# Far phase of layer 1: the square of the decay on ScalarE and one pair of tiles later; the output and gate weights of layer 0 loaded block by block

## The chip, the cores and the metric

One Trainium2 chip, all 8 cores, one launch. Each core works on its own share, with no talk between cores: core 2b takes batch b in forward order, core 2b+1 the same batch reversed (so that every core can run the same program, with forward and backward weights exchanged), and each writes one half of the output columns. The metric is the device time of the slowest core, in microseconds (us).

## The reference, cut to what matters

Two layers, 1024 channels, 8192 latent tokens (a grid of 128 rows by 64 columns) and 256 context tokens per batch. Both layers norm their input, modulate it by a vector made from `c`, mix, project, norm again and add to the stream.

```python
for i in range(2):
    mod = silu(c) @ ada_w[i] + ada_b[i]             # shift, scale, gate
    h = rms_norm(x, norm_pre[i]) * (1 + scl) + sh
    # layer 0: gated linear attention, forward and backward
    q, k, v, g, lr_f, lr_b = split(h @ w_in)
    S = diag(exp(log_gate)) S + k^T v ; o = q S     # chunked scan
    y = (rms_norm(o_f + o_b, norm_w) * silu(g)) @ w_out
    # layer 1: RG-LRU over the grid read column by column
    z, g = split(h @ w_in); z = conv4(z) + conv_b
    r, i_ = sigmoid(z @ w_a + b_a), sigmoid(z @ w_x + b_x)   # 5 blocks of 256
    a = exp(-8 r softplus(-lam))
    u = sqrt(1 - a*a) * (i_ * z); h_t = a h_{t-1} + u        # both directions
    y = ((h_f + h_b) * silu(g)) @ w_out
    x = x + gate * rms_norm(y, norm_post[i])
```

## The kernel before

Five stages, each a block of five instruction streams (sync engine SP, GpSimd as POOL, TensorE, ScalarE as ACT, VectorE as DVE), with a barrier between stages. The order on each engine is written out by hand; semaphores alone tie the streams, and an engine stands still at its first unmet wait.

**Setup** (about 0 to 174 us). TensorE multiplies silu(c) by `ada_w`, 12 pieces of 2 MB (`AW`, a ring of three, loaded by SP; 6 pieces per layer). SP issues piece 6 only after the row of piece 5 has been normed (`row_ok ("np", 0, 5)`). POOL meanwhile issues, on its own DMA queue, the input weights of layer 0 (`WQ`, cast to bf16, 24 loads), the scan mask, eight blocks of `gla_w_out` (`WOS`, 512 KB each in fp32) and eight blocks of the gate weights (`WGP`, cast to bf16). DVE multiplies the eight blocks of `WOS` by the norm weight `GN` into `WOUT` (line 276), after piece 5.

**Pass 1 of layer 0** (about 174 to 925 us) walks over one block of 256 context tokens and sixteen blocks of 512 latent tokens from the end: norm, transposes by DMA (`HT`), projections, decays, the backward state `SF`, and stores of q, k, v, h and state. In block i, DVE runs: `LR` (line 670), two norms of block i+1 (line 629, which wait for POOL's `rs` of line 411), four scans (line 618) with state updates between them, two more norms, the products q and k with the decays (line 657) around the modulation `mod` (line 641). POOL runs `rstd(i+1, 0)`, `state16` of the first chunk, `rstd(i+1, 1)`, and `state16` of the other three. `KK`, two buffers, holds transposed keys for the state.

**Pass 2 of layer 0** (about 925 to 1690 us) reads these back, 66 chunks of 128 tokens, and uses `WGP` (line 865) and `WOUT` (line 903).

**Far phase of layer 1** (about 1690 to 2640 us) runs the scan that comes from the far half of the grid. The work unit is a pair of 128-channel tiles: 5 pairs (p) in each of 17 blocks (i; block 0 is the context with 256 tokens, the others have 512), so `NU` = 85 units. All five streams loop over a step s, and each stage of the pipeline serves unit s minus a fixed lag:

- lag 0: `zin` (TensorE, line 1197, 8 matmuls per tile), `zput` (ACT, line 1287, PSUM to `ZH` in bf16), halo copies to the neighbouring blocks (POOL, lines 1164 and 1165); for the last 8 blocks (`near(i)`) also `glin` (TensorE, line 1238), tanh (ACT, line 1322) and `SGL` (DVE, line 1385)
- lag 6: `conv` (TensorE, line 1229, 8 matmuls), which waits for the halo `("left", u)` that the copies of step u + 5 make, and for DVE to have emptied its bank; the convolved `ZC` (DVE, line 1376); its bf16 copy (POOL, line 1159)
- lag 7: `gate` (TensorE, line 1211, 8 matmuls), four tanh and two exp (ACT, lines 1300 and 1316), and the square of the decay, `Q = A*A` (POOL, line 1179)
- sqrt(0.25 - 0.25 Q) on ACT, line 1328, in groups: tiles 0 to 3 of block i at the end of step 5i+9, tiles 4 to 9 at the end of step 5i+12; each needs its own activation table, loaded before it and replaced after it
- lag 10: DVE forms the input (lines 1394 and 1399, the first of which waits for the sqrt), scans (line 1410) and carries the last column (line 1414)

DVE also modulates the next block's input, three, three and two tiles at p = 2, 3, 4 (line 1337). In a step DVE's order is ZC of lag 6, modulation, `SGL`, then lag 10.

**Near phase** (about 2640 to 3165 us) scans the other way, adds, projects and stores. There ACT makes the square itself (line 1643).

Of the kernel before, what the change touches and what calls it, by code (L numbers as in the profile page):

```python
# [63 lines left out]
def _build(counts):  # L64
# [86 lines left out]
    GROW = sb(LA, "grow", [3])  # L151
    w_in = sig("w_in", 1, 16)
    c_in = sig("const_in", 8, 16)


    with ExitStack() as st:
        AW = [sb(st, "aw%d" % i, [8, 512]) for i in range(3)]
        WOS = sb(st, "wos", [8, D])
        GN = sb(st, "gn", [2])
# [5 lines left out]
        wo_in = sig("wo_in", 1, 16)  # L165
        wg_in = sig("wg_in", 1, 16)
# [3 lines left out]
        wt_ok = sig("w_ready")  # L170
        mod_ok0 = sig("modt_ready")

        with nc.Block() as block:
# [30 lines left out]
            def _(pool):  # L204
# [6 lines left out]
                pool.memset(MH, -0.5).then_inc(*wt_ok.tick("mh"))  # L211
# [35 lines left out]
            def _(dve):  # L247
                dve.memset(SF, 0.0)
                for li in range(2):
                    for ch in range(6):  # L250
# [11 lines left out]
                        if n == 5:  # L262
# [53 lines left out]
    KK = [sb(LA, "kk%d" % i, [4, 4, 128], BF16) for i in range(2)]  # L316
# [23 lines left out]
    with nc.Block() as block:  # L340
        @block.sync
        def _(sp):
# [24 lines left out]
            for i in range(NBLK + 1):  # L367
                ms = kvs(i - 1)
                if i:
# [3 lines left out]
                    for ci in range(nt - 1, -1, -1):  # L373
                        if ci == nt - 1 and i >= 3:
                            sp.wait_ge(*ps[6].at(("kv", kvs(i - 3)[-1])))
                        sp.dma_start_transpose(out=KK[(i - 1) % 2][:, ci], in_=QK[(i - 1) % 2][:, ci, 3].rearrange("p a b -> p (a b)")
                                               ).then_inc(*kk_in.tick((i - 1, ci)))
# [25 lines left out]
        def _(pool):  # L403
# [20 lines left out]
            for i in range(NBLK + 1):  # L424
                ms = kvs(i - 1)
# [6 lines left out]
                for m in ms[1:]:  # L432
                    state16(m)

        @block.tensor
        def _(pe):
            rel = {}

            def state(m):
# [150 lines left out]
        def _(dve):  # L590
# [73 lines left out]
            for i in range(NBLK):  # L664
                ms = kvs(i - 1)
                dve.wait_ge(*ps[4].at(("lr", i)))
                if i:
# [3 lines left out]
                                  ).then_inc(*lr_ok.tick(i))  # L671
                norm(i + 1, 0)
# [391 lines left out]
    with ExitStack() as st:  # L1064
# [37 lines left out]
        def gbank(u, e):  # L1102
            return 6 if e and not near(min(u + 7, NU - 1) // 5) else 4
# [5 lines left out]
        with nc.Block() as block:  # L1109
            @block.sync  # L1110
            def _(sp):
# [3 lines left out]
                for s in range(NU + 11):  # L1115
# [9 lines left out]
                    u = s - 6  # L1125
# [11 lines left out]
                    u = s - 10  # L1137
# [7 lines left out]
            def _(pool):  # L1145
# [3 lines left out]
                for s in range(NU + 11):  # L1149
                    i, p = s // 5, s % 5  # L1150
                    u = s - 6
# [669 lines left out]
```

## Time and profile before

| | us |
|---|---|
| median of 3 runs (lowest, highest) | 3160.4 (3159.43, 3211.09) |
| the profiled execution, its own time | 3167.0 |
| its span (core 6, the slowest) | 3165.2 |
| span of the fastest core (core 4) | 3122.9 |
| far phase, about | 1690 to 2640 |

Of the span PE is busy 76%, DVE 68%, ACT 56%, POOL 37%. These are averages over five stages with different limits. The profile's times count from the first instruction; a busy PE is not PE at its peak, since matmuls are pipelined.

### The profile page before, as it was taken

Reading aid. Unit: us, or ns where it says so; the run is one execution under the profiler, and the core shown is the slowest. Engines: PE = TensorE matmul, PEld = TensorE weight load, DVE = VectorE, ACT = ScalarE, POOL = GpSimd, SP = SyncE. Lnnn points to the kernel's source line nnn. Section 1 sums busy time; section 2 is a strip of 40 time slices with the busy share of each in tenths; the row PEclk is TensorE's granted clock in tenths of the full one; section 3 lists DMA queues with packets and bytes.
Section 4 is the critical chain, followed back from the end, with each engine's and each line's share of the span. In section 5 each row is a group of like instructions: output and inputs, shape, how many; then the busy total and the mean of one; then the engine's idle time right before and its main releaser. Section 6 shows DMA issues by size and latency. Waiting matters only on the chain. (4 is left out here: it accounts for less than half of the span.)

```text
span 3165.2 us, 43012 instructions; the slowest of 8 cores (3122.9 to 3165.2 us)
## 1 busy us (share of the span) xinstructions
PE 2398.3 (76%) x11064; PEld 1066.7 (34%) x11064; DVE 2166.3 (68%) x2795; ACT 1774.9 (56%) x2960; POOL 1179.5 (37%) x1140
## 2 busy tenths in 40 slices
PE   4769988888859679999886776789999962465655
PEld 0133333333325335555443332234444420122222
DVE  0137877777746446666754687878778793799996
ACT  0035565555535346666553666667677763876771
POOL 2002332322324345555553344432222231255656
PEclk8877889988979889999997998899999985587877
DMA  9745777667669999999983010102445337557664
GB/s 242 219 137 168 214 223 211 203 199 193 190 195 256 193 227 276 288 294 258 287 229 96 14 27 14 27 24 77 160 153 167 140 144 164 171 197 218 227 195 162
DMA packets 477318, 560.40 MB, mean 177 GB/s; under 512 B 301068, under 2 KB 311564, under 8 KB 477076
## 3 DMA queue, kind: packets, MB, share of 16 engines
q1 hardware_dynamic: 463000, 535.90, 58.4%
q0 software_dynamic: 14080, 21.76, 4.4%
q8 instruction: 96, 1.57, 0.2%
q14 instruction: 142, 1.16, 0.1%
HBM read 303.77 MB, written 202.26 MB: 160 GB/s over the span
## 5 line engine op out<-in xcount | busy, mean ns | idle before, releaser
L419 POOL TENSOR_TENSOR sbt<-sf,elb 128x1024 bf16<-128x1024 f32 x65 | 173.4, 2667 | 476.9 <-DVE sf L599 400.3
L903 PE MATMUL ps<-wout,ogt 128*128 128x512 bf16 x1056 | 265.6, 397 | 91.8 <-DMA ogt<-og 50.9
L1197 PE MATMUL ps<-hl,win 128*128 128x512 bf16 (+1 forms) x1360 | 317.1, 378 | 1.7 <-DVE hl L1337 1.7
L482 PE MATMUL ps<-ht,wq 128*128 128x512 bf16 (+1 forms) x1088 | 274.7, 418 | 47.5 <-DVE qk L657 47.5
L1159 POOL CAST zc<-zc 128x1024 bf16<-128x1024 f32 (+1 forms) x85 | 98.7, 1161 | 524.7 <-DVE zc L1376 494.9
L1588 PE MATMUL ps<-wo,hg 128*128 128x512 bf16 x640 | 186.9, 454 | 137.1 <-DVE hg L1690 79.7
L1229 PE MATMUL ps<-zh,diag 128*128 128x512 bf16 (+1 forms) x680 | 181.4, 415 | 126.5 <-POOL zh L1165 113.7
L865 PE MATMUL ps<-wgp,lh 128*128 128x512 bf16 x1056 | 242.6, 383 | 21.8 <-DMA lh<-h_s 21.8
L470 PE MATMUL ps<-wq,ht 128*128 128x512 bf16 x1056 | 251.9, 394 | 0.3 <-DVE qk L657 0.2
L1287 ACT CAST zh<-ps 128x512 bf16<-128x512 f32 (+1 forms) x170 | 97.1, 571 | 258.8 <-PE ps L1197 247.1
L618 DVE TENSOR_TENSOR_SCAN cb<-cm,eb 128x1024 f32<-128x1024 bf16 (+1 forms) x72 | 164.2, 2284 | 103.7 <-ACT eb L534 103.7
L980 ACT ACTIVATE s16f<-sf,elf 128x256 bf16<-128x256 f32 x260 | 110.9, 496 | 199.4 <-DVE sf L1026 198.9
L1410 DVE TENSOR_TENSOR_SCAN hb<-ra,hc,ti 128x512 f32<-128x512 f32 (+1 forms) x170 | 217.6, 1321 | 0.0
L1014 DVE SCALAR_TENSOR_TENSOR ty<-ps,rsy,gpl 128x1024 f32<-128x1024 f32 x66 | 84.7, 1284 | 181.7 <-POOL rsy L835 181.7
L1211 PE MATMUL ps<-zc,wgb 128*128 128x512 bf16 (+1 forms) x680 | 176.2, 377 | 28.0 <-ACT ra L1300 22.5
L523 ACT CAST vv<-ps 128x1024 bf16<-128x1024 f32 x66 | 66.2, 1003 | 231.5 <-PE ps L470 231.5
L1197 PEld LDWEIGHTS ps<-hl,win 128*128 128x128 bf16 x1360 | 135.5, 100 | 158.9 <-issue 13.3
L1179 POOL TENSOR_TENSOR qq<-ra 128x1024 f32<-128x1024 f32 (+1 forms) x85 | 166.4, 1958 | 52.8 <-ACT ra L1316 51.3
L1394 DVE SCALAR_TENSOR_TENSOR ti<-ti,qq 128x1024 f32<-128x1024 f32 (+1 forms) x85 | 118.6, 1396 | 95.5 <-ACT qq L1328 95.5
L482 PEld LDWEIGHTS ps<-ht,wq 128*128 128x128 bf16 x1088 | 114.8, 107 | 199.1 <-issue 125.2
L903 PEld LDWEIGHTS ps<-wout,ogt 128*128 128x128 bf16 x1056 | 102.4, 101 | 215.8 <-issue 127.9
L1557 POOL TENSOR_TENSOR hf<-hf,hbl 128x1024 f32<-128x1024 f32 x40 | 107.0, 2675 | 176.1 <-DVE hc L1717 165.9
(153 smaller groups left out, 5466.5 us busy)
## 6 DMA issues: line engine op xcount, KB each, us to landing
lqk<-qk_s SPq DMA_DIRECT2D x66, 512.0 KB, 6.7
xt<-x SPq DMA_DIRECT2D x64, 512.0 KB, 5.6
qk_s<-qk SPq DMA_DIRECT2D x16, 2048.0 KB, 8.3
lx<-x SPq DMA_DIRECT2D x64, 512.0 KB, 7.5
aw<-ada_w SPq DMA_DIRECT2D x12, 2048.0 KB, 19.6
zc_s<-zc SPq DMA_DIRECT2D x40, 512.0 KB, 2.7
hb_s<-hb SPq DMA_DIRECT2D x40, 512.0 KB, 2.7
zcf<-zc_s SPq DMA_DIRECT2D x40, 512.0 KB, 4.9
```

The source lines that it names most:

```text
L419: pool.tensor_tensor(SBT[m % 2], SF, ELB[:, :, kid(m):kid(m) + 1].broadcast_to([128, 4, 256]), ALU.mult).then_inc(*sb_ok.tick(m))
L470: m = pe.matmul(bank(p + hf), HT[i % 2][:, tt, dc, :], WQ[:, dc, hf * 512:(hf + 1) * 512], start=dc == 0, stop=dc == 7)
L482: m = pe.matmul(bank(p + h2)[:, 0:nt * 128], WQ[:, dc, c0:c0 + 128], HT[i % 2][:, 0:nt, dc, :], start=dc == 0, stop=dc == 7)
L618: m = dve.tensor_tensor_scan(o, CM[:, s], l, 0.0, ALU.mult, ALU.add)
L865: m = pe.matmul(bank(hf), LH[j % RL][:, dc, :], WGP[:, dc, hf * 512:(hf + 1) * 512], start=dc == 0, stop=dc == 7)
L903: m = pe.matmul(bank(2 + hf), OGT[j % 2][:, vc, :], WOUT[:, vc, hf * 512:(hf + 1) * 512], start=vc == 0, stop=vc == 7)
L1179: pool.tensor_tensor(Q[:, 2 * (u % 5):2 * (u % 5) + 2, 0:N], a, a, ALU.mult).then_inc(*aa_ok.tick(u))
L1197: m = pe.matmul(bank(e)[:, 0:N], WIN[:, dc, ct * 128:(ct + 1) * 128], hview(i)[:, dc, :], start=dc == 0, stop=dc == 7)
L1211: m = pe.matmul(bank(b0 + g)[:, 0:N], WGB[g][:, dt, p, e * 128:(e + 1) * 128], tp(ZC16, u, 4)[:, dt, 0:N], start=dt == 0, stop=dt == 1)
L1229: m = pe.matmul(bank(2 + e)[:, 0:N], DIAG[:, ct, j, :], ZH[i % 2][:, ct, j + 1:j + 1 + N], start=j == 0, stop=j == 3)
L1410: dve.tensor_tensor_scan(tp(HB, u, 4)[:, e, 0:N][:, ::-1], A[:, co, 0:N][:, ::-1], TI[:, co, 0:N][:, ::-1], HC[:, 1, co:co + 1], ALU.mult, ...
L1588: m = pe.matmul(bank(b0 + hf), HG[i % 2][:, ct, tt * 128:(tt + 1) * 128], WO[:, ct, hf * 512:(hf + 1) * 512], start=ct == 0, stop=ct == NC ...
```

## The change

Layer 1, far phase. The square of the decay moves from POOL (a product of two fp32 tiles) to ACT (activation Square, behind the two exp of the same unit, with the wait for the older `t_ok` in front of it). Everything from `conv` on comes one step later: conv, ZC and the bf16 copy at lag 7, gate, tanh, exp and square at lag 8, the sqrt groups at steps 5i+10 and 5i+13, DVE's scan at lag 11. The lag-0 work, halo copies among it, and the modulation stay where they are. All loops have one more step.

Layer 0. `WOS` shrinks from eight blocks to one. In pass 1 POOL issues, at the head of iteration i, block i-1 of `gla_w_out` (i = 1 to 8, from i = 2 on after DVE has used the block before), and block i-9 of the gate weights (i = 9 to 16). DVE scales block i-2 in iteration i (i = 2 to 9), between `LR` and the first norm. `KK` has one buffer, and its transposes wait for the state of the block before instead of the one before that.

```diff
@@ setup
         AW = [sb(st, "aw%d" % i, [8, 512]) for i in range(3)]
-        WOS = sb(st, "wos", [8, D])
-        GN = sb(st, "gn", [2])
...
-                for dc in range(8):
-                    r0 = slice(dc * 128, (dc + 1) * 128)
-                    pool.dma_start(out=WOS[:, dc, :], in_=gwout_d[r0, :]).then_inc(*wo_in.tick(dc))
-                for dc in range(8):
-                    r0 = slice(dc * 128, (dc + 1) * 128)
-                    pool.dma_start(out=WGP[:, dc, :], in_=gwin_d[r0, 2048:3072]).then_inc(*wg_in.tick(dc))
                 pool.wait_ge(*w_in.at("cm"))
-                pool.wait_ge(*wg_in.at(7))
...
-                            dve.wait_ge(*c_in.at("gn"))
-                            dve.wait_ge(*wo_in.at(7))
-                            for dc in range(8):
-                                dve.tensor_scalar(WOUT[:, dc, :], WOS[:, dc, :], GN[:, dc % 2:dc % 2 + 1], None, ALU.mult)
@@ pass 1 of layer 0
-    KK = [sb(LA, "kk%d" % i, [4, 4, 128], BF16) for i in range(2)]
+    KK = sb(LA, "kk", [4, 4, 128], BF16)
+    WOS = sb(LA, "wos", [D])
...
-                        if ci == nt - 1 and i >= 3:
-                            sp.wait_ge(*ps[6].at(("kv", kvs(i - 3)[-1])))
+                        if ci == nt - 1 and i >= 2:
+                            sp.wait_ge(*ps[6].at(("kv", kvs(i - 2)[-1])))
...
             for i in range(NBLK + 1):
+                if 1 <= i < 9:
+                    r0 = slice((i - 1) * 128, i * 128)
+                    if i > 1:
+                        pool.wait_ge(*wt_ok.at(("wout", i - 2)))
+                    pool.dma_start(out=WOS, in_=gwout_d[r0, :]).then_inc(*wo_in.tick(i - 1))
+                elif 9 <= i < 17:
+                    r0 = slice((i - 9) * 128, (i - 8) * 128)
+                    pool.dma_start(out=WGP[:, i - 9, :], in_=gwin_d[r0, 2048:3072]).then_inc(*wg_in.tick(i - 9))
                 ms = kvs(i - 1)
                 if i + 1 < NBLK:
                     rstd(i + 1, 0)
...
+            pool.wait_ge(*wg_in.at(7))
...
+                if 2 <= i < 10:
+                    dve.wait_ge(*wo_in.at(i - 2))
+                    dve.tensor_scalar(WOUT[:, i - 2, :], WOS, GN[:, i % 2:i % 2 + 1], None, ALU.mult
+                                      ).then_inc(*wt_ok.tick(("wout", i - 2)))
                 norm(i + 1, 0)
@@ far phase of layer 1
-            return 6 if e and not near(min(u + 7, NU - 1) // 5) else 4
+            return 6 if e and not near(min(u + 8, NU - 1) // 5) else 4
...
-                    u = s - 7
-                    if 0 <= u < NU:
-                        N = width(u // 5)
-                        pool.wait_ge(*ta_ok.at((u, 1, "a")))
-                        if u >= 5:
-                            pool.wait_ge(*t_ok.at((u - 5, "t")))
-                        a = A[:, 2 * (u % 5):2 * (u % 5) + 2, 0:N]
-                        pool.tensor_tensor(Q[:, 2 * (u % 5):2 * (u % 5) + 2, 0:N], a, a, ALU.mult).then_inc(*aa_ok.tick(u))
...
-                for s in range(NU + 8):
-                    if 0 <= s - 6 < NU:
-                        if s == 6:
+                for s in range(NU + 9):
+                    if 0 <= s - 7 < NU:
+                        if s == 7:
                             pe.wait_ge(*diag_ok.at(0))
-                        conv(s - 6, 0)
-                        conv(s - 6, 1)
+                        conv(s - 7, 0)
+                        conv(s - 7, 1)
...
+                        if u >= 5:
+                            act.wait_ge(*t_ok.at((u - 5, "t")))
+                        act.wait_ge(*ta_ok.at((u, 1, "a")))
+                        pr = slice(2 * (u % 5), 2 * (u % 5) + 2)
+                        act.activation(Q[:, pr, 0:width(u // 5)], A[:, pr, 0:width(u // 5)], AF.Square
+                                       ).then_inc(*aa_ok.tick(u))
...
-                    for g, p0, n, last in ((0, 0, 4, 9), (1, 4, 6, 12)):
+                    for g, p0, n, last in ((0, 0, 4, 10), (1, 4, 6, 13)):
```

The other lines of the diff only put 7 for 6, 8 for 7, 11 for 10 and 12 for 11 in the loops of the far phase, and rename the semaphore of a memset.

## Rows read from the trace of the kernel before

**Rows 1.** Windows: length, busy PE, PEld, DVE, ACT, POOL; PE clock, DMA share, GB/s.
```profile
0.00:103.00 103.00, 46.09 (x81) 7.62 (x82) 4.99 (x7) 1.50 (x2) 22.07 (x46) 0.81 0.97 232
925.00:1690.00 765.00, 635.90 (x3692) 340.01 (x3692) 453.22 (x786) 419.19 (x1121) 377.46 (x484) 0.94 1.00 250
1690.00:2200.00 510.00, 398.25 (x1808) 177.25 (x1808) 384.29 (x510) 326.15 (x466) 180.87 (x181) 0.92 0.13 34
2200.00:2640.00 440.00, 360.47 (x1594) 153.20 (x1592) 354.42 (x436) 289.89 (x400) 130.69 (x147) 0.94 0.42 148
```

**Rows 2.** PE in time, setup: start, duration, what, idle before.
```profile
72.27 9.95 PE L231 MATMUL ps<-aw,cv 128*2 128x512 f32 x16 [9.44 <-DMA aw<-ada_w]
...
102.81 8.34 PE L231 MATMUL ps<-aw,cv 128*2 128x512 f32 x16 [3.48 <-DMA aw<-ada_w]
...
124.50 43.77 PE L231 MATMUL ps<-aw,cv 128*2 128x512 f32 x96 [9.69 <-DMA aw<-ada_w]
```

**Rows 3.** DMA queues: packets, MB, share of 16 engines; 0:104, 60:70 and 104:175.
```profile
q0 software_dynamic: 5904, 11.01, 54.1%
...
q0 software_dynamic: 556, 2.02, 61.9%
...
q1 hardware_dynamic: 6248, 12.60, 56.6%
```

**Rows 4.** Pass 1, one block: DVE and POOL in time.
```profile
482.03 0.73 DVE L670 TENSOR_SCALAR lr<-ps,grow 128x512 bf16<-128x512 f32 x1
482.69 1.40 DVE L629 TENSOR_SCALAR xn<-xt,rs 128x1024 bf16<-128x1024 f32 x2
487.59 2.29 DVE L618 TENSOR_TENSOR_SCAN cb<-cm,eb 128x1024 f32<-128x1024 bf16 x1 [3.51 <-ACT eb L534]
...
476.24 0.73 POOL L411 TENSOR_TENSOR rs<-rs,mhalf 128x2 f32<-128x2 f32 x1
```

**Rows 5.** Pass 1: a wait row of the whole stage, and two windows of one block.
```profile
DVE xn L629 <- DMA ht<-xn: 43.3, 23, 3.2
...
484.00:486.00 2.00, 2.00 (x11) 0.89 (x11) 0.09 (x1) 1.66 (x2) 0.00 (x0) 1.00 0.36 73
...
492.00:494.00 2.00, 2.00 (x13) 0.99 (x12) 1.66 (x1) 1.91 (x6) 2.00 (x1) 1.00 1.00 364
```

**Rows 6.** Waits, 1700 to 2200 us: who for whom, us, times, longest.
```profile
PE ps L1229 <- POOL zh L1165: 102.9, 36, 7.7
DVE ti L1394 <- ACT qq L1328: 71.9, 11, 9.3
```

**Rows 7.** PE in time, the conv of single steps, far blocks and then near ones.
```profile
1764.73 3.38 PE L1229 MATMUL ps<-zh,diag 128*128 128x512 bf16 x8 [4.30 <-POOL zh L1165]
...
1955.54 1.89 PE L1229 MATMUL ps<-zh,diag 128*128 128x512 bf16 x8 [1.40 <-POOL zh L1165]
...
1977.73 3.57 PE L1229 MATMUL ps<-zh,diag 128*128 128x512 bf16 x8 [7.65 <-POOL zh L1165]
...
2089.10 3.33 PE L1229 MATMUL ps<-zh,diag 128*128 128x512 bf16 x8 [7.64 <-POOL zh L1165]
...
2145.93 1.89 PE L1229 MATMUL ps<-zh,diag 128*128 128x512 bf16 x8 [1.80 <-POOL zh L1165]
...
2537.84 1.89 PE L1229 MATMUL ps<-zh,diag 128*128 128x512 bf16 x8 [1.50 <-POOL zh L1165]
```

**Rows 8.** Far phase, one far block: ACT, DVE and POOL in time.
```profile
1969.24 1.23 DVE L1394 SCALAR_TENSOR_TENSOR ti<-ti,qq 128x1024 f32<-128x1024 f32 x1 [9.11 <-ACT qq L1328]
...
1974.63 1.41 DVE L1376 SCALAR_TENSOR_TENSOR zc<-zh,cw,ps 128x512 f32<-128x512 bf16 x2
...
1977.66 2.91 DVE L1394 SCALAR_TENSOR_TENSOR ti<-ti,qq 128x1024 f32<-128x1024 f32 x1
...
1977.54 1.95 POOL L1179 TENSOR_TENSOR qq<-ra 128x1024 f32<-128x1024 f32 x1
```

**Rows 9.** The same square on ACT, near phase: count, ns min/median/max, first and last start.
```profile
L1643 ACT ACTIVATE qqf<-raf x45: 629/1057/1061, 2670.4 to 3077.1; 128x1024 f32<-128x1024 f32 x40, 128x512 f32<-128x512 f32 x5
```

More of the change, by code:

```diff
@@ L151, in _build @@
     GROW = sb(LA, "grow", [3])
+    GN = sb(LA, "gn", [2])
     w_in = sig("w_in", 1, 16)
+    wo_in = sig("wo_in", 1, 16)
+    wg_in = sig("wg_in", 1, 16)
+    wt_ok = sig("w_ready")
     c_in = sig("const_in", 8, 16)
@@ L169, in _build @@
         row_ok = sig("row_ready")
-        wt_ok = sig("w_ready")
+        mh_ok = sig("mh_ready")
         mod_ok0 = sig("modt_ready")
@@ L210, in _ @@
                 pool.dma_start(out=CM, in_=cmask_d).then_inc(*w_in.tick("cm"))
[L211 to L217 removed]
+                pool.memset(MH, -0.5).then_inc(*mh_ok.tick("mh"))
                 pool.wait_ge(*w_in.at("cm"))
[L219 removed]
             @block.tensor
@@ L373, in _ @@
                     for ci in range(nt - 1, -1, -1):
-                        if ci == nt - 1 and i >= 3:
-                            sp.wait_ge(*ps[6].at(("kv", kvs(i - 3)[-1])))
-                        sp.dma_start_transpose(out=KK[(i - 1) % 2][:, ci], in_=QK[(i - 1) % 2][:, ci, 3].rearrange("p a b -> p (a b)")
+                        if ci == nt - 1 and i >= 2:
+                            sp.wait_ge(*ps[6].at(("kv", kvs(i - 2)[-1])))
+                        sp.dma_start_transpose(out=KK[:, ci], in_=QK[(i - 1) % 2][:, ci, 3].rearrange("p a b -> p (a b)")
                                                ).then_inc(*kk_in.tick((i - 1, ci)))
@@ L1114, in _ @@
                 sp.dma_start(out=CW, in_=lcwT_d).then_inc(*l_in.tick("cw"))
-                for s in range(NU + 11):
+                for s in range(NU + 12):
                     i, p = s // 5, s % 5
@@ L1148, in _ @@
                 pool.memset(HC, 0.0).then_inc(*halo_ok.tick("hc"))
-                for s in range(NU + 11):
+                for s in range(NU + 12):
                     i, p = s // 5, s % 5
-                    u = s - 6
+                    u = s - 7
                     if 0 <= u < NU:
@@ L1251, in _ @@
                 rel[7] = cc_ok.at(("hbi", 1))
-                for s in range(NU + 8):
-                    if 0 <= s - 6 < NU:
-                        if s == 6:
+                for s in range(NU + 9):
+                    if 0 <= s - 7 < NU:
+                        if s == 7:
                             pe.wait_ge(*diag_ok.at(0))
-                        conv(s - 6, 0)
-                        conv(s - 6, 1)
+                        conv(s - 7, 0)
+                        conv(s - 7, 1)
                     if s < NU:
                         zin(s, 0)
-                    if 0 <= s - 7 < NU:
-                        gate(s - 7, 0)
+                    if 0 <= s - 8 < NU:
+                        gate(s - 8, 0)
                     if s < NU:
                         zin(s, 1)
-                    if 0 <= s - 7 < NU:
-                        gate(s - 7, 1)
+                    if 0 <= s - 8 < NU:
+                        gate(s - 8, 1)
                     if s < NU and near(s // 5):
@@ L1301, in tanhs @@
                                        scale=0.5).then_inc(*ta_ok.tick((u, e, g)))
-                for s in range(NU + 8):
-                    u = s - 7
+                for s in range(NU + 9):
+                    u = s - 8
                     if s < NU:
@@ L1363, in _ @@
                 m.then_inc(*diag_ok.tick(0))
-                for s in range(NU + 11):
+                for s in range(NU + 12):
                     i, p = s // 5, s % 5
-                    u = s - 6
+                    u = s - 7
                     if 0 <= u < NU:
@@ L1386, in _ @@
                                                      ).then_inc(*sgl_ok.tick((s, e)))
-                    u = s - 10
+                    u = s - 11
                     if 0 <= u < NU:
```

8 lines of the change are left out of this document (3 added, 5 removed).

## The prediction, blind

> **What bounds the kernel now.** Read the table of windows by stage first, then, stage by stage, the wait that ends last.
>
> Setup: the 16 DMA engines are busy for a 0.97 share until 103 us [rows 1], and each product of the first six stands idle until its 2 MB piece has landed [rows 2]. The second half (six products in 43.8 us) no longer does, apart from its first. So the first half is set by DMA, and everything on the other queue competes with `ada_w`: POOL's queue takes more than half of the engines' time, 54.1% of 104 us [rows 3].
>
> Pass 1 is no pure DMA stage, but in each block DMA is full for some 25 us (share 1.00 at 492 us against 0.36 at 484), and DVE's norm waits 43.3 us in all for transposes that queue there [rows 5]. Pass 2 is full of DMA throughout (share 1.00) [rows 1]; nothing in it changes.
>
> The far phase has two halves. In the one without `glin` (to about 2110 us) no engine is full: PE 398, DVE 384, ACT 326 of 510 us [rows 1]. Here a loop of latencies rules. The wait rows name its two closing points: PE's conv stands 102.9 us for POOL's halo copy, DVE 71.9 us for the sqrt [rows 6]. One block, with A the step whose end makes the six-tile sqrt (conv at 1955.54): DVE is released 13.7 us later, at 1969.24, having idled 9.1; it reaches the ZC of the next step 5.4 us later, at 1974.63 [rows 8]; POOL copies this ZC and only then the halo, and conv of step C, two after A, starts at 1977.73, 3.1 us after that, having idled 7.65 [rows 7]. Steps C to the next A take the rest. From 1764.73 to 2089.10 there are six such blocks, 54.1 us each [rows 7]. In the half with `glin` a step is nearly all PE (360 of 440 us busy, with the drain in it [rows 1]); a block takes (2537.84 - 2145.93)/7 = 56.0 us and loses about 1.6 us to the halo [rows 7].
>
> **The change part by part.** The sum is made against the profiled execution: 3167.0 us, of which 3165.2 are its span; the median of the three runs, 3160.4, lies 6.6 below it, and I subtract from the median.
>
> 1. Loads that leave the setup. 16 loads of 128 rows go. The stage's POOL queue has 5904 packets from 41 loads, 144 each, so 2304 leave. While they ran, at 60 to 70 us, 556 packets took 61.9% of 160 engine-us: 0.178 us each [rows 3]. 2304 x 0.178 / 16 = 25.6 us of full DMA, the most that can be won. What is late next is PE. Alone, the other queue moved 6248 packets in the 40 us or so in which it ran in the second half, some 155 per us [rows 3]. With POOL's queue empty from about 61 us, piece 3 lands near 65 instead of 72, pieces 4 and 5 by 72 and 79. Piece 3 starts at 65; three products at 7.3 (43.8/6) to 9.95 us each [rows 2] end at 87 to 95; I take 89 for the 111.15 (102.81 + 8.34) of before. Gain 22, from 17 to 27. DVE's eight scalings after piece 5 lay beside the wait for piece 6 (idle 9.69 on PE [rows 2]); they give nothing.
>
> 2. The loads in pass 1. DVE's scaling adds one instruction, some 0.7 us, in eight blocks, between `LR` and the norms. What waits behind it: POOL stands at the head of its iteration for this scaling, and `rstd`, which used to be ready at 477, 5 us ahead of `LR` [rows 4], now comes after it. Counting from the end of `LR` at 482.7: scaling 0.7, issue of the DMA 0.6 (46 instructions of POOL, nearly all of them issues, took 22.07 us in the setup [rows 1], 0.5 each), `rstd` 1.1, two norms 1.4, with the handovers about 4.1 us; the scan started at 487.59, 4.9 after, and DVE had 3.51 us idle there [rows 4]. Covered, by some 0.8 us; an issue of 1.5 us would show. SP's transposes of these norms come later still. Each load is 1.6 us of full DMA (144 x 0.178 / 16). The first eight go out at about 484, where the share is 0.36, and the others some 8 us earlier, ahead of the full stretch [rows 5]. If none of it fits, it pushes the transposes back: 16 x 1.6 = 26; if all does, 0. I take 4, from -3 to 15, nearer the lower end because of the 0.36. The single `KK` costs nothing: the state of the block before is read before the last products of its successor's step, which SP awaits anyway. Pass 2 starts with the weights in place: 0, within 3.
>
> The Trainium skill (SBUF — State Buffer, "A bandwidth-pool intuition that's wrong (but worth ruling out)") says that a DMA issued by GpSimd can't write its descriptors while VectorE runs a 2-port operation, 3.1 us instead of 0.62. By that page, as an estimate, the issue would take 2.5 us more, 1.7 beyond the cover, some 14 us for eight blocks: part 2 would be 18 instead of 4. But at that point DVE itself waits for POOL, so the value stays 4.
>
> 3. The far blocks without `glin`. The Square on ACT has its price in the near phase: 1.06 us, median 1057 ns [rows 9], no table load between it and the exp. It enters the path from A to the sqrt: 13.7 becomes 14.8. DVE's 5.4 stay. The 3.1 us to conv C shrink to 0.8: the halo is made a step earlier, and what is left is DVE emptying the first bank (half of the 1.41 us pair [rows 8]). A to C: 21.0 instead of 22.2. The three steps from C to the next A took 31.9 us. There conv no longer waits for POOL, and DVE sets the pace. DVE's busy time in a block is 54.1 - 9.1 = 45.0 us; in it the square on POOL slows it: 2.91 us for an operation that takes 1.23 without, beside a square of 1.95 [rows 8]. At 1 us for each of five squares 40 us are left, 8.0 a step; with some jitter 8.5, three steps 25.5. New block: 46.5; gain 7.6 x 6 = 46. Lower end of the block: DVE's 40 plus 1.5 left of contention with the bf16 copy, 41.5 (-76 in all). Upper end: ACT. Its busy share before is 326 of 510, 64% [rows 1], so about 34.5 of 54.1, and five squares make it 40 of 46.5; if its bursts (sqrt with two table loads) meet the new pace badly, the block is 51 (-19). I take 46.5, which both loads allow.
>
> The Trainium skill (SBUF — State Buffer, "Who interferes with whom") has a VectorE instruction with two SBUF inputs and a GpSimd one that reads SBUF exclude each other wholly. The row shows 1.7 of 1.95 us lost. By the page a square frees up to 1.95 us of DVE and the remaining copy blocks wholly, which would put the block near 45 to 48, either side of the value taken.
>
> 4. The blocks with `glin`. The halo wait (1.5 to 1.8 us a block [rows 7]) goes; the square moves each of two sqrts back by about 0.4 us, less than its 1.06 since ACT waits there for `glin`, and gate waits for ACT after a sqrt. Net -1.2 x 8 = -10, from -14 to +2.
>
> 5. Ends. One step more: at the head it holds `zin` only, at the tail one more DVE step of about 8 us, while the DVE-bound middle has one step less (-8.5) and the first steps lose their halo waits (4.30 at 1764.73 [rows 7]). Together +1, from -5 to +9.
>
> Sum: -22 + 4 - 46 - 10 + 1 = -73; 3160.4 - 73 = 3087 us. The far phase should end its 950 us after about 895.
>
> **Rivals.**
>
> a) ACT takes the place of POOL. The far block falls to 51 only: 3087 + 27 = 3114. For it: after the change ACT, DVE and the loop have nearly equal periods. Against it: ACT's 64%.
>
> b) The loads hit the full stretch of pass 1, 1.3 to 1.6 us a block: 3087 + 20 = 3107. For it: 43.3 us of waits for transposes [rows 5]; against it: where the loads are issued.
>
> c) PE stays slow in the setup or something else than DMA holds the pieces, so that part 1 gives 0 to 5: about 3107. Speaks against it: six products without a wait in 43.8 us [rows 2].
>
> d) More than forecast: the sqrt comes in time and DVE alone sets 41.5 to 43 us: 3087 - 25 = 3062.
>
> e) Slower than before. The square is serial on ACT, and if the loop runs through ACT in every step rather than once a block, each of 80 steps takes 1.15 us more and the halo's step of slack frees nothing: +92, less the setup's 22, plus 4: 3234. It decides from the point where ACT has less than 1.15 us free in a step; it had (510 - 326)/510 of 10.8 us, 3.9 [rows 1].
>
> f) The change doesn't do what it says: the halo wait is only a symptom of a late ZC, and conv waits just as long for DVE. Then parts 3 and 4 give 10: 3133.
>
> **How the numbers follow.** Forecast 0.62 (3065 to 3110), a 0.10, b 0.06, c 0.05, d 0.08, e 0.03, f 0.06. The likeliest gives 3087. The range 3058 to 3130 takes in a to d and leaves out e, most of f and the corners of the bounds. A measurement of this kernel tells 2%, 63 us, from no change; the line lies at 3097. Of the forecast three quarters lie below it, with d and a little of the rest 0.61; slower by over 2% is e, 0.03; 0.36 within.
>
> **What the changed profile would show.** The row of PE waiting for POOL's halo (102.9 us) gone or under 15; conv of one block to the next 44 to 49 us; a wait of DVE for the sqrt still there, 2 to 7 us a block instead of 9; POOL's far phase busy time down by 166 us and ACT's up by 88; DVE's 2.91 us rows gone. Setup: the last product of piece 5 ends at 85 to 92 and pass 1 starts near 152. Pass 1 longer by less than 15 us. Wrong it would be if PE's conv waited for DVE's ZC as long as it did for the halo, or if the stretch from the first `LR` to pass 2 grew by over 20 us.

## The result, and the profile after

| | median of all runs (lowest to highest) | profiled execution | its span (slowest core, 6) |
|---|---|---|---|
| before | 3166.12 us (3159.43 to 3211.09, 4 runs) | 3167.0 us | 3165.2 us |
| after | 3067.57 us (3056.91 to 3134.72, 4 runs) | 3073.97 us | 3072.4 us |

The ratio is 0.9697, with a 95% interval of 0.963 to 0.9763: faster. Here and below, ratios leave out executions in which one half of the chip ran slower than the other at a lower clock, as in the 3134.72 us of after. 3087 was forecast; the measured median lies 19 us below it and inside the range (3058 to 3130).

First the time by stage. I cut each span at the first load of `xt` (end of the setup), the first load of pass 2's `lh`, the cast of `cbh` (start of the far phase) and the load of `wgf` (start of the near phase). Each core has its own cuts:

| us | setup | pass 1 | pass 2 | far phase | near phase | sum |
|---|---|---|---|---|---|---|
| before, core 6 | 174.3 | 751.9 | 762.5 | 948.2 | 528.3 | 3165.2 |
| after, core 6 | 146.1 | 756.3 | 762.1 | 879.8 | 528.1 | 3072.4 |
| before, mean of 8 cores | 173.2 | 752.7 | 742.9 | 948.2 | 524.0 | 3141.0 |
| after, mean of 8 cores | 149.5 | 757.8 | 739.6 | 881.7 | 526.6 | 3055.2 |

The table of windows of after, for these five stages. Its columns are those of [rows 1].

```profile
0.00:146.10 146.10, 100.79 (x256) 25.06 (x256) 14.12 (x27) 1.50 (x2) 13.80 (x31) 0.87 0.79 207
146.10:902.40 756.30, 589.59 (x2643) 257.79 (x2676) 540.48 (x692) 408.42 (x539) 219.85 (x148) 0.88 0.73 204
...
1664.50:2544.30 879.80, 737.94 (x3334) 329.06 (x3400) 689.73 (x945) 697.16 (x952) 147.69 (x239) 0.94 0.29 94
```

And the same two stages of before that changed most:

```profile
0.00:174.30 174.30, 106.66 (x256) 25.88 (x256) 19.32 (x35) 1.50 (x2) 22.12 (x47) 0.83 0.80 210
...
1688.70:2636.90 948.20, 758.72 (x3400) 330.45 (x3400) 740.00 (x945) 617.33 (x867) 309.77 (x323) 0.93 0.26 87
```

In the far phase POOL lost 162 us of busy time (309.77 to 147.69; 166 forecast), ACT gained 80 (617.33 to 697.16; 88 forecast), and DVE, whose instructions are the same 945, lost 50.

**Setup.** PE in time; it answers to [rows 2]. Then the DMA queue of POOL from 0 to 61 us; it answers to [rows 3].

```profile
54.81 30.60 PE L224 MATMUL ps<-aw,cv 128*2 128x512 f32 x64 [6.67 <-DMA aw<-ada_w]
...
98.39 43.04 PE L224 MATMUL ps<-aw,cv 128*2 128x512 f32 x96 [8.58 <-DMA aw<-ada_w]
```

```profile
q0 software_dynamic: 3600, 4.72, 49.9%
```

The queue has 3600 packets for 5904, so the 2304 are gone. Four products (64 matmuls) now run as one row from 54.81 to 85.41, where each stood idle for its own piece. After that one wait of 8.58 us is left, for piece 6.

**Pass 1.** One block where `wout` is scaled: DVE, and then POOL, in time. It answers to [rows 4].

```profile
496.58 0.73 DVE L670 TENSOR_SCALAR lr<-ps,grow 128x512 bf16<-128x512 f32 x1
497.24 0.74 DVE L674 TENSOR_SCALAR wout<-wos,gn 128x1024 bf16<-128x1024 f32 x1
500.46 1.42 DVE L629 TENSOR_SCALAR xn<-xt,rs 128x1024 bf16<-128x1024 f32 x2 [2.48 <-POOL rs L401]
501.79 2.28 DVE L618 TENSOR_TENSOR_SCAN cb<-cm,eb 128x1024 f32<-128x1024 bf16 x1
```

```profile
498.54 0.62 POOL L419 DMA_DIRECT2D wos<-gla_w_out  x1 [8.17 <-DVE wout L674]
499.24 0.19 POOL L399 TENSOR_SCALAR rs<-ss 128x2 f32<-128x2 f32 x1
499.57 0.71 POOL L401 TENSOR_TENSOR rs<-rs,mhalf 128x2 f32<-128x2 f32 x1
```

The chain is the forecast one: `LR` ends at 497.3, the scaling at 498.0, the issue is out by 499.2, `rs` is there at 500.3, the scan starts at 501.79, 4.5 us after the end of `LR` (4.1 forecast, 4.9 before). DVE has a new wait of 2.48 us for POOL, and the 3.51 us for ACT ahead of the scan [rows 4] are gone. In this block a wait has changed its name and costs nothing. The waits of the norm in the whole kernel (us, times), which answer to [rows 5]:

```profile
  DMA ht<-xn: 52.8, 27
  POOL rs L401: 27.5, 8
```

Before, the row for `rs` was 10.3 us in one wait, at the start of the stage. That wait is still there (9.8 us); the seven new ones are the blocks in which POOL stands for the scaling of `wout`. The transposes are waited for 9.5 us more than before on this core. On the other cores the difference runs from +8.6 to +17.6 us, but on cores 4 and 5 it is about -10.

**Far phase.** Waits from 1680 to 2100 us, who for whom, us, times, longest. It answers to [rows 6].

```profile
PE ps L1225 <- DVE zc L1378: 55.0, 15, 7.8
DVE ti L1396 <- ACT qq L1330: 52.2, 13, 6.3
```

PE's wait for POOL's halo (102.9 in 500 us) is gone from the list. What PE waits for now is DVE's ZC. The 55.0 us of it all lie in the six blocks without `glin`; in the same six blocks of before, 1764.73 to 2089.10, the halo cost 86.8:

```profile
PE ps L1229 <- POOL zh L1165: 86.8, 30, 7.7
```

So over equal work PE waits for 63% of what it did. One block in time, PE's conv, which answers to [rows 7]. Step A starts at 1896.68 and the next one at 1942.29; C is the step at 1918.72:

```profile
1896.68 1.89 PE L1225 MATMUL ps<-zh,diag 128*128 128x512 bf16 x7 [0.21 <-DVE zc L1378]
...
1905.09 1.89 PE L1225 MATMUL ps<-zh,diag 128*128 128x512 bf16 x8 [1.33 <-DVE zc L1378]
...
1918.72 3.57 PE L1225 MATMUL ps<-zh,diag 128*128 128x512 bf16 x8 [6.57 <-DVE zc L1378]
...
1928.47 1.90 PE L1225 MATMUL ps<-zh,diag 128*128 128x512 bf16 x8
...
1935.38 1.90 PE L1225 MATMUL ps<-zh,diag 128*128 128x512 bf16 x8
...
1942.29 1.90 PE L1225 MATMUL ps<-zh,diag 128*128 128x512 bf16 x8
```

The same block on DVE and on ACT; it answers to [rows 8].

```profile
1912.34 1.23 DVE L1396 SCALAR_TENSOR_TENSOR ti<-ti,qq 128x1024 f32<-128x1024 f32 x1 [5.14 <-ACT qq L1330]
...
1917.72 1.40 DVE L1378 SCALAR_TENSOR_TENSOR zc<-zh,cw,ps 128x512 f32<-128x512 bf16 x2
...
1920.43 1.21 DVE L1396 SCALAR_TENSOR_TENSOR ti<-ti,qq 128x1024 f32<-128x1024 f32 x1
...
1935.57 1.25 DVE L1396 SCALAR_TENSOR_TENSOR ti<-ti,qq 128x1024 f32<-128x1024 f32 x1 [1.06 <-ACT qq L1330]
```

```profile
1901.19 1.06 ACT L1319 ACTIVATE qq<-ra 128x1024 f32<-128x1024 f32 x1
...
1907.02 1.06 ACT L1319 ACTIVATE qq<-ra 128x1024 f32<-128x1024 f32 x1
1908.10 1.28 ACT L1330 ACT_TABLE_LOAD   x1
1909.39 2.76 ACT L1330 ACTIVATE qq<-qq 128x3072 f32<-128x3072 f32 x1
```

DVE is released 15.7 us after A and reaches the next ZC 5.4 us later, and conv C starts 1.0 us after that: A to C 22.0 us, where it was 22.2. The rest of the block, C to the next A, takes 23.6 us (1942.29 - 1918.72), where it was 31.9. In it PE has no gap, and DVE only the 1.06 us ahead of the row at 1935.57, for the other sqrt. The row of 2.91 us [rows 8] has no successor: of the full-width instructions of `ti<-ti,qq` none takes longer than 1.25.

I split the far phase of core 6 at four starts of conv (pair 8, 38, 43, 78; each pair of tiles has one conv step). The first end is the start of the far phase, the last its end:

| us | start to pair 8 | six blocks without `glin` | pair 38 to 43 | seven blocks with `glin` | rest |
|---|---|---|---|---|---|
| before | 76.0 | 324.4 (54.1 each) | 56.8 | 391.9 (56.0 each) | 99.1 |
| after | 74.3 | 271.4 (45.2 each) | 56.5 | 385.2 (55.0 each) | 92.4 |

The windows of these six and seven blocks, after, and the six of before:

```profile
1738.83:2010.26 271.43, 219.19 (x942) 94.99 (x962) 225.35 (x289) 235.62 (x310) 69.56 (x90) 0.92 0.11 25
2066.71:2451.90 385.19, 365.34 (x1648) 162.40 (x1681) 303.16 (x400) 310.07 (x429) 46.53 (x105) 1.00 0.41 144
```

```profile
1764.73:2089.10 324.37, 234.21 (x960) 97.11 (x961) 255.18 (x290) 205.21 (x276) 130.99 (x121) 0.89 0.09 20
```

### The profile page after: what moved, and what is told of

It reads as the page before. It is cut to its first block and busy times, and to the rows that moved or that the text cites. A ratio compares the mean times of both kernels' runs of the same rounds, so it can differ in the third digit from the quotient of the medians.

```text
span 3072.4 us, 42840 instructions; the slowest of 8 cores (3041.4 to 3072.4 us)
## 1 busy us (share of the span) xinstructions
PE 2348.8 (76%) x10878; PEld 1062.7 (35%) x11064; DVE 2110.3 (69%) x2795; ACT 1854.7 (60%) x3045; POOL 1014.8 (33%) x1055
## 5 line engine op out<-in xcount | busy, mean ns | idle before, releaser
L907 PE MATMUL ps<-wout,ogt 128*128 128x512 bf16 x993 | 253.3, 400 | 105.7 <-DMA ogt<-og 55.0
L1590 PE MATMUL ps<-wo,hg 128*128 128x512 bf16 x627 | 197.5, 477 | 133.8 <-DVE hg L1692 82.7
L470 PE MATMUL ps<-wq,ht 128*128 128x512 bf16 x1023 | 235.5, 381 | 2.0 <-issue 0.2
L1225 PE MATMUL ps<-zh,diag 128*128 128x512 bf16 (+1 forms) x668 | 168.0, 394 | 67.8 <-DVE zc L1378 66.9
L1412 DVE TENSOR_TENSOR_SCAN hb<-ra,hc,ti 128x512 f32<-128x512 f32 (+1 forms) x170 | 203.1, 1235 | 0.0
L850 POOL TENSOR_TENSOR lx<-ty,lx 128x1024 f32<-128x1024 f32 x66 | 157.1, 2381 | 8.7 <-DVE ty L1018 5.0
L1590 PEld LDWEIGHTS ps<-wo,hg 128*128 128x128 bf16 x640 | 72.6, 116 | 251.5 <-issue 242.0
```

Of the source, the lines that this page charges most:

```text
L470: m = pe.matmul(bank(p + hf), HT[i % 2][:, tt, dc, :], WQ[:, dc, hf * 512:(hf + 1) * 512], start=dc == 0, stop=dc == 7)
L850: pool.tensor_tensor(LX[k % RX], TY[k % 2], LX[k % RX], ALU.add).then_inc(*x1_ok.tick(k))
L907: m = pe.matmul(bank(2 + hf), OGT[j % 2][:, vc, :], WOUT[:, vc, hf * 512:(hf + 1) * 512], start=vc == 0, stop=vc == 7)
L1225: m = pe.matmul(bank(2 + e)[:, 0:N], DIAG[:, ct, j, :], ZH[i % 2][:, ct, j + 1:j + 1 + N], start=j == 0, stop=j == 3)
L1412: dve.tensor_tensor_scan(tp(HB, u, 4)[:, e, 0:N][:, ::-1], A[:, co, 0:N][:, ::-1], TI[:, co, 0:N][:, ::-1], HC[:, 1, co:co + 1], ALU.mult, ...
L1590: m = pe.matmul(bank(b0 + hf), HG[i % 2][:, ct, tt * 128:(tt + 1) * 128], WO[:, ct, hf * 512:(hf + 1) * 512], start=ct == 0, stop=ct == NC ...
```

## The experiments

Each kernel was compared with the kernel before on its own chip; the ratios are against that. Stage lengths are means of the eight cores, blocks those of core 6. Line numbers differ a little from kernel to kernel; the tiles are the same.

**1 and 2. The two halves of the change, each alone.** `loads_only` is the kernel before with the late loads; `far_only` is the kernel before with the far phase of after.

> The kernel before with the part on layer 0 alone (late loads, one key buffer). Theory (the loads' 25 us of DMA leave a setup that waits for DMA, and fit beside pass 1): setup 24 to 28 us shorter, pass 1 4 to 5 us longer, the far phase unchanged at 948 us; whole kernel 20 to 25 us less than before. Rival (the shift of pass 1 and pass 2 changes the far phase too, or the parts hang together): the far phase changes by over 5 us, or the sum of this run and of the far part alone misses the 96 us of both by over 15.

> The kernel before with the far part alone (square on ACT, all one pair later). Theory: the far phase takes 880 us instead of 948, all other stages as before; whole kernel 66 to 70 us less. Rival (the parts hang together): less than 55 or more than 80.

Measured: `loads_only` 0.9925 (0.989 to 0.996), setup 147.1, pass 1 757.1, far phase 947.7. `far_only` 0.9786 (0.9719 to 0.9853), setup 171.7, pass 1 749.2, far phase 880.7. So the loads give 26 in the setup and cost 4.4 in pass 1, and the far part gives 67.5 in the far phase; its setup and pass 1 are 1.5 and 3.5 shorter than those of before, though their code is the same, which shows how far two executions differ there. The parts add up to what the change shows (0.75% and 2.14% for 3.03%), and the far phase of `loads_only` is that of before: neither feeds on the other.

**3. The square on ScalarE, all lags as before.**

```
-  pool.tensor_tensor(Q[:, 2 * (u % 5):2 * (u % 5) + 2, 0:N], a, a, ALU.mult).then_inc(*aa_ok.tick(u))
...
+  act.activation(Q[:, pr, 0:width(u // 5)], A[:, pr, 0:width(u // 5)], AF.Square).then_inc(*aa_ok.tick(u))
```

> Far phase: the square moved to ACT, but every lag as before. Theory (the halo wait is the larger half, since each step's conv still stands behind POOL's copy of the late ZC): a far block takes 51 to 53 us instead of 54.1, the blocks with the gate projection 0 to 1 us more, the far phase 0 to 15 us less. Rival (what counts is that POOL's square no longer slows VectorE): 45 us less or more, most of the 68.

Measured: 1.0061 (1.0037 to 1.0085), far phase 962.3, 14.1 longer. The expectation was wrong in its sign: the square alone costs time. The waits of this kernel from 1680 to 2100 us:

```profile
PE ps L1221 <- POOL zh L1165: 105.5, 35, 8.8
DVE ti L1392 <- ACT qq L1326: 86.1, 14, 10.4
POOL zh L1164 <- ACT zh L1279: 84.6, 29, 6.0
```

POOL is free of the square and yet PE waits for its halo at least as long as before (102.9 in 500 us [rows 6], 105.5 in 420 here). POOL itself now stands 84.6 us for ACT (37.1 in the 500 us of before), which writes `ZH` only after the square of the pair before: the square has moved from one engine of this chain to another. One block of its conv:

```profile
1886.50 1.89 PE L1221 MATMUL ps<-zh,diag 128*128 128x512 bf16 x8 [1.27 <-POOL zh L1165]
...
1909.86 3.57 PE L1221 MATMUL ps<-zh,diag 128*128 128x512 bf16 x8 [8.80 <-POOL zh L1165]
...
1941.68 1.89 PE L1221 MATMUL ps<-zh,diag 128*128 128x512 bf16 x8 [1.41 <-POOL zh L1165]
```

A to C is 23.4 us, 1.2 more than before (one square in the chain to the sqrt, 1.06 [rows 9]). C to A is 31.8, the same as the 31.9 of before. DVE no longer shares anything with a square on POOL, and over the six blocks its busy time falls from 255.18 to 224.44 us, but the halo holds the steps apart all the same:

```profile
1744.80:2074.21 329.41, 234.20 (x941) 97.58 (x961) 224.44 (x288) 236.31 (x306) 60.83 (x90) 0.87 0.09 20
```

**4. All one pair later on every engine, the square left on GpSimd.**

```
-  conv(s - 6, 0)
...
+  conv(s - 7, 0)
...
-  gate(s - 7, 0)
+  gate(s - 8, 0)
...
-  u = s - 10
+  u = s - 11
```

> Far phase: everything from conv on one pair later, but the square still on POOL. Theory: conv no longer waits for the halo, VectorE is still slowed by the square; a far block takes 48 to 50 us, the far phase 30 to 42 us less. Rival 1 (POOL's square is what counts): under 15 us less. Rival 2 (after the change ScalarE is full and the square is better off on POOL): 65 us less or more, as much as both or better.

Measured: 0.9816 (0.9769 to 0.9863), far phase 887.9, 60.3 shorter, half as much again as expected. Its waits from 1680 to 2100 us:

```profile
PE ps L1229 <- DVE zc L1376: 54.2, 26, 3.0
...
DVE ti L1394 <- ACT qq L1328: 20.7, 9, 4.9
```

The halo wait is gone without moving the square. The six blocks take 46.95 us each, with five nearly even steps (8.9 to 10.1 us) in which PE waits for DVE's ZC 26 times, never for more than 3.0 us, and DVE hardly waits for the sqrt. DVE sets the pace of all of them, slowed by the square beside it; in their window it is busy for 265.49 of 281.68 us:

```profile
1735.35:2017.03 281.68, 228.28 (x942) 95.43 (x961) 265.49 (x289) 205.96 (x278) 133.49 (x120) 0.94 0.10 22
```

The blocks with `glin` take 54.3 us.

**5. The square made twice on ScalarE**, the kernel after otherwise.

```
+  act.activation(Q[:, pr, 0:width(u // 5)], A[:, pr, 0:width(u // 5)], AF.Square).then_inc(*ab_ok.tick(u))
+  act.wait_ge(*ab_ok.at(u))
   act.activation(Q[:, pr, 0:width(u // 5)], A[:, pr, 0:width(u // 5)], AF.Square).then_inc(*aa_ok.tick(u))
```

> The changed kernel, with each square made twice on ACT (the same result written again): one more 1.06 us instruction in each of 85 units. Theory (after the change ScalarE sets the pace of the far blocks, 45.3 us each): five more instructions lengthen a far block by 4 to 6 us, the blocks with the gate projection by 1 to 3 us, the far phase by 35 to 60 us. Rival (ScalarE only feeds the one loop through the sqrt, VectorE sets the rest): 1 to 2 us a block, the far phase 10 to 25 us longer.

Measured: 0.9893 (0.9845 to 0.9941), far phase 943.7, 62 longer than after, just over the 35 to 60 expected. Blocks without `glin` 50.3 (+5.0 for five squares), with it 58.1 (+3.1). The squares alone would be 85 x 1.06 = 90, so more than two thirds of ACT's added time reaches the end. One block of its conv:

```profile
1884.24 1.89 PE L1226 MATMUL ps<-zh,diag 128*128 128x512 bf16 x7 [0.15 <-issue]
...
1910.66 3.57 PE L1226 MATMUL ps<-zh,diag 128*128 128x512 bf16 x8 [10.94 <-DVE zc L1382]
...
1934.99 1.89 PE L1226 MATMUL ps<-zh,diag 128*128 128x512 bf16 x8 [0.18 <-issue]
```

A to C is 26.4 us (22.0 after), C to A 24.3 (23.6): the added squares cost in the chain to the sqrt, not in the steps behind it. After the change it is ACT that sets the pace from A to the sqrt. For the rest it is not; there DVE and PE both have hardly a gap (C to A above), and no run tells these two apart.

**6. The scan part of VectorE (and the store of its result) one pair later still.**

```
-  u = s - 11
+  u = s - 12
```

> The changed kernel, with the input and scan on DVE (and the store of the scan) one step later still, lag 12, so that no step waits for a sqrt made at the end of the same step. Theory (ScalarE is full): the wait of DVE for the sqrt goes, but a far block stays at 42 to 45.5 us, since ScalarE needs about 40; the far phase 0 to 15 us less. Rival (the wait for the sqrt, 5 to 6 us a block, is what the block still loses): 5 us a block, 30 us less or more. Rival 2 (ScalarE's tanh then waits for the scan of the pair five before, which is only one step behind): slower.

Measured: 0.9697 (0.9648 to 0.9746), far phase 883.0: nothing, on balance. But it is a sum of two large changes, and the theory, that ScalarE would hold the block at 42 us or more, missed: each rival came true in one half. The six blocks without `glin` fell from 45.2 to 39.1 us, and the seven with it rose from 55.0 to 60.6. Its waits from 2060 to 2500 us, in the blocks with `glin`:

```profile
DVE sgl L1387 <- ACT tg L1324: 99.6, 36, 4.7
PE ps L1207 <- ACT ra L1296: 63.6, 39, 6.1
...
ACT ra L1296 <- DVE hb L1412: 33.9, 20, 5.0
```

The rows fit this account. ACT's tanh waits for the scan of the pair five before (they share `ra`), the scan stands on DVE behind `sgl`, `sgl` waits for ACT's `tg`, and `tg` stands behind the tanh: a loop that the twelfth step closes. Experiments 9 to 11 test it.

**7. Square on GpSimd for the pairs of near blocks, on ScalarE for the others.**

```
+  if 0 <= u < NU and near(u // 5):
+      pool.tensor_tensor(Q[:, 2 * (u % 5):2 * (u % 5) + 2, 0:N], a, a, ALU.mult).then_inc(*ab_ok.tick(u))
...
+  if not near(u // 5):
       act.activation(Q[:, pr, 0:width(u // 5)], A[:, pr, 0:width(u // 5)], AF.Square).then_inc(*aa_ok.tick(u))
```

> The changed kernel, but for the last 8 blocks (those with the gate projection) the square stays on POOL, one pair later; for the others on ACT. Theory, from the two halves of the single runs (a block with the gate projection took 54.3 us with the square on POOL and 55.0 with it on ACT): the far phase 3 to 8 us less than the 880 of the change, and the kernel as fast or 0.2% faster. Rival (the tail, which VectorE sets, takes the gain back): no difference or up to 5 us more.

Measured: 0.9752 (0.9707 to 0.9796), far phase 884.8, 3 longer than after, where 3 to 8 less was expected; the rival holds. Blocks with `glin` 54.6 for 55.0, so 3 us won; the six steps from pair 78 to 84, where PE has no `glin` any more and DVE sets the pace, 55.6 for 50.0 (55.1 before). The tail takes back more than the blocks give.

**8. The gate's eight loads back in the setup.**

```
+  for dc in range(8):
+      r0 = slice(dc * 128, (dc + 1) * 128)
+      pool.dma_start(out=WGP[:, dc, :], in_=gwin_d[r0, 2048:3072]).then_inc(*wg_in.tick(dc))
...
-  elif 9 <= i < 17:
...
```

> The changed kernel, with the eight loads of the gate weights back in the setup (their DMA work is half of what was moved). Theory (the setup was set by the work of its DMA engines, the moved loads being 25.6 us of it): the setup is 12 to 14 us longer than after the change, about 160, and pass 1 gets back 1 to 3 of its 5 us. Rival (only the last loads held the pieces up, TensorE is the bound with half of them gone): setup under 5 us longer; or (they were all it took) over 20.

Measured: 0.9755 (0.9697 to 0.9814), setup 160.1 for the 146.6 to 146.9 of the three runs measured beside it (experiments 5 to 7), pass 1 755.4 for their 755.6 to 758.4. Half of the 2304 packets costs 13 us in the setup, half of the forecast 25.6. A gain in pass 1 is not clear of the spread.

**9 to 11. The lag of twelve only where it helps.** The scan part goes twelve steps behind up to step 44, takes two pairs in step 45, where the `glin` products begin, and goes on eleven behind. `lag12_to44` switches at step 56 instead. `change_again` is the kernel after on the same chip.

```
-  u = s - 11
-  if 0 <= u < NU:
+  for u in ((s - 12,) if s < 45 else (s - 12, s - 11) if s == 45 else (s - 11,)):
+      if 0 <= u < NU:
```

> The changed kernel with VectorE's scan part (and SyncE's store of its result) one pair of tiles later still, twelve steps behind instead of eleven, but only up to step 44; at step 45, where the glin products begin, it takes two pairs and then goes on eleven behind. With lag twelve everywhere the six far blocks without glin took 39.1 to 40 us instead of 45.2 and the seven blocks with glin 60.6 to 61 instead of 55.0. If the second number comes from the loop over tanh, sgl and scan, and not from anything left behind by the first, this kernel keeps the first (6 x 5.6 = 34 us less) and has blocks with glin near 55: far phase 846 to 855, total about 3035 to 3045, ratio to the kernel before 0.958 to 0.964. Rival: the pair taken twice at step 45 delays the blocks behind it, or what the early blocks gain is waited for later (PE by then ahead of the others by as much): far phase 870 to 883, ratio 0.966 to 0.970.

> The same with the switch back at step 56, eleven steps later, so that two of the seven blocks with glin run at lag twelve. By the loop over tanh, sgl and scan these two take some 61 us and not 55: far phase 10 to 13 us longer than with the switch at step 45. By the rival, that the blocks with glin are paid for by the lead gained before them, both switches give the same far phase.

> The changed kernel, for comparison with the two on the same chip: ratio to the kernel before 0.970 (0.965 to 0.975), far phase 882 to 886 as the mean of the cores.

| | ratio to before | far phase | cores 0 to 5 alone |
|---|---|---|---|
| `lag12_to33` | 0.9634 (0.9583 to 0.9685) | 848.0 | 845.1 |
| `lag12_to44` | 0.9652 (0.9618 to 0.9686) | 857.3 | 857.0 |
| `change_again` | 0.9732 (0.9697 to 0.9767) | 885.2 | 882.6 |

The switch at step 45 keeps both halves: 37 us off the far phase of after, and a ratio 1% below that of the change beside it. The median is 3039.58 us. The switch eleven steps later costs 12 of them by the third column, as expected (10 to 13), and 9 by the mean of all cores. So the blocks with `glin` are slow at lag twelve by themselves, whatever ran before them. The block of change-over, pair 38 to 43, pays for the step given back: 61.6 us for 56.5. Windows of `lag12_to33`: the six blocks without `glin`, and four with it.

```profile
1751.04:1985.85 234.81, 214.02 (x942) 89.46 (x960) 222.30 (x286) 231.08 (x306) 72.46 (x89) 1.00 0.13 28
2047.45:2267.33 219.88, 208.75 (x942) 92.72 (x960) 175.22 (x233) 176.88 (x245) 26.59 (x60) 1.00 0.40 135
2322.40:2447.30 124.90, 123.99 (x473) 51.25 (x482) 85.07 (x111) 90.47 (x125) 14.06 (x31) 0.83 0.37 137
```

39.1 us a block, with ACT busy for 231.08 of 234.81: here it is full, and what is left to win in these blocks is ACT's own work. The four blocks with `glin` take 55.0 us each. The last row is a later stretch of two blocks on core 6 with a granted clock of 0.83: a block takes 62.5 us there, where cores 0 and 2 have 55.0 throughout. Cores 6 and 7 have far phases of 858.5 and 855.0 us, the other six 844.5 to 845.4, hence the third column of the table.

## Why the prediction was right, and where its sizes were off

By parts, on core 6, whose span fell by 92.8 us:

| part | forecast | measured |
|---|---|---|
| 1 setup | -22 | -28.2 (-23.7 as the mean of the cores) |
| 2 pass 1 | +4 | +4.4 (+5.1) |
| 3 six blocks without `glin` | -46 | -52.9 |
| 4 blocks with `glin` | -10 | -6.7 |
| 5 ends | +1 | -8.8 (-1.7 head, -0.4 change-over, -6.7 tail) |
| pass 2 and near phase | 0 | -0.6 |

- **Part 1, DMA bound.** Shown by the packets (2304 fewer), by experiment 1, and by experiment 8, where half of the packets is worth half of the time. The bound of 25.6 us that I took for the most was in fact about what the kernels with the late loads showed (24 to 27, as the mean of the cores). PE did come next, as forecast: from 54.81 us on it runs four products without a wait. But they took 7.65 us each (30.60/4), and so the one of piece 3 began at 62.5 where I had 65, and the three up to piece 5 took 23 where I had 24. Their end, 85.4 us, is at the early edge of the forecast (85 to 92), and pass 1 starts at 146 and not at 152: what I had held back for a late PE was not needed on this core. On cores 4 and 5 it was: with a granted clock of 0.80 up to 85 us (0.86 on core 6) and 52 us for the six products of the second half (43 on core 6), their setup is only 13 and 12 us shorter than before; the other six gain 25 to 30. Rival c is out.
- **Part 2, the cover.** It held where it was counted (the scan 4.5 us after `LR` for 4.9 before), and rival b, the loads in the full stretch, did not come. What pass 1 pays is 4 to 5 us. Six cores wait longer for the transposes, but cores 4 and 5 wait about 10 us less and still take 4.9 and 2.8 us more, so the cause of these 4 to 5 us stays open. No run has the loads with two key buffers, so the single `KK` isn't tested by itself either.
- The Trainium skill (SBUF — State Buffer, "A bandwidth-pool intuition that's wrong (but worth ruling out)") has 3.1 us instead of 0.62 for a transfer issued by GpSimd beside a 2-port VectorE operation. In the blocks with `wout` no row can test it, since DVE stands idle there while the issue takes its 0.62 us (498.54), as the prediction had it; the 18 us for part 2 did not come. Two rows, DVE and then POOL, show a later issue beside VectorE's modulation: it stays at 0.64 us, though DVE works right through it. So these operations don't hold the issue back; whether they are 2-port ones no run shows.

```profile
661.97 3.61 DVE L641 TENSOR_SCALAR ht<-ht,gv,modt 128x512 bf16<-128x512 bf16 x6
```

```profile
663.76 0.64 POOL L422 DMA_DIRECT2D wgp<-gla_w_in  x1
```

- **Part 3, the loop of latencies.** The mechanism was right: the halo wait was a cause, not a symptom (rival f is out; over the six blocks PE waits 55.0 us for ZC now where it waited 86.8 for the halo). The block fell to 45.2 us, 1.3 under the forecast, as the sum of two misses. A to C took 22.0 and not 21.0: I let one square into the chain to the sqrt and otherwise kept 13.7, but between A and the sqrt ACT now works without a gap, 5.83 us from one square to the next (1901.19, 1907.02), and the sqrt comes 15.7 us after A. C to A took 23.6 and not 25.5: I had taken DVE's busy time in a block as 54.1 - 9.1 = 45.0, but the window of before gives 255.18/6 = 42.5, so there was less work and more idle than I read. The relief that I put at 1 us a square was right against the kernel before: 42.5 to 225.35/6 = 37.6, 5.0 us for five squares; `square_only`, with all lags as before, gives the same (224.44/6 = 37.4).
- The whole exclusion that the Trainium skill states (SBUF — State Buffer, "Who interferes with whom") would have freed up to 1.95 us for each square of that length; the windows show 1.0 on the mean, half of that. Part of the gap is squares that ran in DVE's idle time: in `lag_only`, where DVE has next to none, its busy time is 265.49/6 = 44.2 us a block, and a square costs (44.2 - 37.6)/5 = 1.3. Whether the other 0.6 is a milder exclusion no run here shows.
- **What part does what** I had not separated; experiments 3 and 4 do. The step of slack gives 60 of the 67 us. The square on ACT gives 7 more if the slack is there, and costs 14 if it isn't. In the lag's company it frees DVE (46.95 to 45.2 us a block, and the tail: 55.2 to 50.0 us in six steps), and costs 5 in the seven blocks with `glin` (54.3 to 55.0). Of rival e, the square as a serial cost, this is what is real: +14 and not +92, and only without the lag. My own expectations of these two runs both missed, for one reason: I had taken the square on POOL as the cause of the late halo. It is the missing step. Conv at the head of a step needs the halo that ACT and POOL make in the step just before it; whichever of the two is late, conv waits.
- **Part 4** came to 1.0 us a block where 1.2 was forecast, for seven blocks; the eighth lies in the ends. Experiment 5 shows why it isn't more: ACT's work counts there, too.
- **Part 5 is the term that was mis-sized most**, by 10 us. I priced the added step at the tail at DVE's 8 us and forgot that the tail is DVE's: without squares on POOL its six steps take 50.0 us for 55.1. Experiment 7 shows it by putting these squares back: 55.6.
- **Rivals a and d.** After the change ACT and DVE share the bound as a) had it, at 45.2 us and not at 51; experiment 5, with 50.3, shows what a) would have looked like. d) had a block of 41.5 to 43 with DVE alone; experiment 6 went to 39.1, and there it is ACT that is full.

The sum of -73 is short by 20 us of what this execution shows: parts 1, 3 and 5 gave 23 more than forecast, part 4 gave 3 less. The share of chance on "within 2%" (0.36) was the price of the bounds; the ratio's interval, 0.963 to 0.9763, lies wholly beyond that line.

## What to carry to other kernels

In a ring of engines that work on consecutive steps, look first for a hand-over from one step to the very next (here ACT and POOL make the halo in one step, and PE needs it at the head of the next), and give it a step; moving work between engines pays only after that, and may cost before. A change that comes out even should be cut by phase before it is dropped: experiment 6 was -37 and +39, and switching the lag where the work changes kept the first half. Take an engine's busy time from the window of the very blocks in question, not as the period less its longest wait.

## What the runs showed of the hardware

- **What an idle PE costs twice.** Eight conv matmuls take 1.89 us when PE stood idle for 1.33 us ahead of them (after, at 1905.09), 3.06 us after 3.03 us idle (`lag_only`, at 1911.40), and 3.57 us after 6.57 us (after, at 1918.72). In that last stretch the granted clock, the share of full speed that PE was given, is 0.50, the lower of its two levels (1.2 GHz; first row). The granted clock of the six blocks without `glin` is 0.89 before, 0.92 after and 1.00 in `lag12_to33`, and PE's mean time for a matmul in them falls with it: 244 ns (234.21 us/960), 233 (219.19/942), 227 (214.02/942). So a removed wait also takes some PE time with it, which I had not put into the sum.

```profile
1918.70:1922.30 3.60, 3.58 (x9) 1.34 (x10) 3.50 (x5) 0.70 (x1) 2.37 (x3) 0.50 0.00 0
```

```profile
1911.40 3.06 PE L1229 MATMUL ps<-zh,diag 128*128 128x512 bf16 x8 [3.03 <-DVE zc L1376]
```

- **DMA packets as a currency.** 0.178 us a packet, read while two queues competed, priced both the setup (25.6 us for 2304 packets; 24 to 27 measured) and its half (12.8; 13 measured). In pass 1, where DMA is not full all the time, the same 2304 cost 4 to 5 us.
